# Reordering the mixing stage of a retention, convolution and expert-retrieval layer

### Which function is being tuned?

```python
y = y * lax.rsqrt(jnp.mean(y * y, axis=-1, keepdims=True) + EPS)
branch_a = (y * jax.nn.silu(g_ret)) @ w_ret_o
u = glu_a * jax.nn.sigmoid(glu_b)
u = _depthwise_conv(u, conv_w, conv_b)                       # width 31, per channel
u = jax.nn.silu(_layer_norm(u, conv_norm_g, conv_norm_b))    # over the 1024 channels
branch_b = u @ w_conv_o
merged = jax.nn.sigmoid(gate_a) * branch_a + jax.nn.sigmoid(gate_b) * branch_b
return merged @ w_out
```

### Which lines change?

It moves work between and within the units of `mix`; the arithmetic is the same.

- Order: ga, ret, gb, conv, out instead of ga, gb, conv, ret, out. The transposed gated values (`yg`) are made after ga1 instead of after conv1, and the merge happens in the conv units. SyncE's load of the three broadcast rows comes behind the load of gb0 instead of that of ret0, four units earlier in the order.
- Splits: ga0 is split in x3 and ga1 in v0, while nothing is split in v1 to v3 (before: ga0 in v2, ga1 in v3). In the conv units the merge stands between the two halves of a split.
- Context: `keep_context` stands right behind the taps of x4, ahead of the split of x1; before, it stood behind both, at the head of x0.
- Layer norm of the convolution: its mean, its variance and root and its scaling move from v1, ga0 and ga1 to v0 and v2, with the square-root table asked for in v0. The eight Silu steps are spread over ga0 to ret1 instead of standing together in ga2, and both Sigmoid steps of gate a come after them. The root of y stays in ga0, now ahead of that unit's split, with the gating (`gate_y`) right behind it instead of in ga2.

```diff
     def split_high(self, act, n):
-        if not self.is_split(n):
+        if n is None or not self.is_split(n):
             return
...

-    def split_low(self, engine, eng, n, which):
-
-        if not self.is_split(n):
+    def split_low(self, engine, eng, n, which, halves=(0, 1)):
+
+        if n is None or not self.is_split(n):
             return
-        halves = (which,) if self.kinds[n] == "both" else (0, 1)
-        for half in halves:
+        for half in (which,) if self.kinds[n] == "both" else halves:
             raw, hi, lo = self.places(n, half)
...

-MIX_ORDER = (run_of("g", 0, 3) + [("x", 4)] + run_of("x", 0, 3) + run_of("v", 0, 3) + run_of("ga", 0, 3) + run_of("gb", 0, 3) + run_of("conv", 0, 3)
-             + run_of("ret", 0, 3) + [("out", n) for n in (0, 2, 1, 3)])
+MIX_ORDER = (run_of("g", 0, 3) + [("x", 4)] + run_of("x", 0, 3) + run_of("v", 0, 3) + run_of("ga", 0, 3) + run_of("ret", 0, 3) + run_of("gb", 0, 3)
+             + run_of("conv", 0, 3) + [("out", n) for n in (0, 2, 1, 3)])

 WEIGHTS_DONE = ("x", 0)
+
+
+def split_next(name, i, n, unit):
+
+    early = {("x", 3): ("ga", 0), ("v", 0): ("ga", 1), ("v", 1): None, ("v", 2): None, ("v", 3): None}
+    if (name, i) not in early:
+        return n + 2
+    return unit[early[name, i]] if early[name, i] else None

...
     WARM = 8
+    SILU_AT = {("ga", 0): (0,), ("ga", 1): (1, 2), ("ga", 3): (3, 4), ("ret", 0): (5, 6), ("ret", 1): (7,)}

...
         t_hi, t_lo = ([w[:, b * D:(b + 1) * D].rearrange("p (k n) -> p k n", k=KT) for b in range(2)] for w in (w_hi, w_lo))
-        slot_of = {"yg": 0, "merged": 1}
+        slot_of = {"yg": 0, "merged": 0}
         y, silu_g, gate_a = (p.sb("mx_" + n, [P, D])[:] for n in ("y", "silu_g", "gate_a"))
...
                     sp.dma_start(keys[:], a["keys"]).then_inc(keys_loaded, 16)
-                if n == unit["ret", 0]:
+                if n == unit["gb", 0]:
                     sp.wait_ge(late_stored, 16)
...
                     keep_sums()
-                stream.split_high(act, n + 2)
+                stream.split_high(act, split_next(name, i, n, unit))
                 if name == "g" and i % 2:
...
                     read(s.activation(gate_a[:, at], out, ACT.Square, accum_out=y_sums[:, i:i + 1]), f"v{i}")
-                if (name, i) == ("v", 2):
+                if (name, i) == ("v", 0):

...
                     s.activation(conv_squares, cv[:], ACT.Square).then_inc(squared, 1)
-                if (name, i) == ("ga", 0):
+                    s.activation(warm[:], ones[:, 0:1], ACT.Sqrt)
+                if (name, i) == ("v", 2):
                     c_root.on_scalar(act)
+                if (name, i) == ("v", 3):
                     y_root.on_scalar(act)
+                for k in SILU_AT.get((name, i), ()):
+                    act.wait_ge(scaled, k + 1)
+                    s.activation(cv[:, k, :], cv[:, k, :], ACT.Silu, bias=conv_cols[:, 2, k:k + 1], scale=conv_cols[:, 1, k:k + 1]).then_inc(silued, 1)
                 if (name, i) == ("ga", 2):
-
-                    for k in range(KT):
-                        act.wait_ge(scaled, k + 1)
-                        s.activation(cv[:, k, :], cv[:, k, :], ACT.Silu, bias=conv_cols[:, 2, k:k + 1], scale=conv_cols[:, 1, k:k + 1]).then_inc(silued, 1)
-                if name == "ga" and i % 2:
-                    gate("ga", i // 2, gate_a, ACT.Sigmoid)
+                    turned_high("yg", 0)
+                    turned_high("yg", 1)
+                if (name, i) == ("ret", 1):
+                    gate("ga", 0, gate_a, ACT.Sigmoid)
+                    gate("ga", 1, gate_a, ACT.Sigmoid)
                 if (name, i) == ("gb", 0):
...
                     gate("gb", i // 2, gate_b, ACT.Sigmoid)
-                if (name, i) == ("conv", 1):
-                    turned_high("yg", 0)
-                    turned_high("yg", 1)
-                if (name, i) == ("ret", 2):
+                if (name, i) == ("conv", 2):
                     turned_high("merged", 0)
...

+            def take_taps(done, name, i):
+                after = done + TAPS.get((name, i), 0)
+                for w in range(done, after):
+                    convolve(nc, dve, branch, convolved, LAST_PAIR, w)
+                return after
+
+            def gate_ret(half):
+
+                at = slice(half * HALF, (half + 1) * HALF)
+                stream.wait_used(dve, unit["ret", 2 * half + 1])
+                wait_read(dve, f"ga{half:d}")
+                read(v.tensor_tensor(gate_a[:, at], bank_of(f"ret{half:d}")[:], gate_a[:, at], ALU.mult), f"ret{half:d}")
+
+            def merge(n, half):
+
+                at = slice(half * HALF, (half + 1) * HALF)
+                stream.wait_used(dve, n)
+                wait_read(dve, f"gb{half}")
+                read(v.tensor_tensor(merged[:, at], bank_of(f"conv{half}")[:], gate_b[:, at], ALU.mult), f"conv{half}")
+                wait_read(dve, f"ret{half}", f"conv{half}")
+                v.tensor_tensor(merged[:, at], merged[:, at], gate_a[:, at], ALU.add).then_inc(merged_ready, 1)
+
             def scale_out(half):
...
                 n += base
+                ahead = split_next(name, i, n, unit)
                 if (name, i) == ("out", 0):
...
                         add_shift(k)
-                if (name, i) == ("x", 0):
+                    taps_done = take_taps(taps_done, name, i)
                     for k in range(KT):
                         keep_context(k)
-                stream.split_low(v, dve, n + 2, 1)
-                for w in range(taps_done, taps_done + TAPS.get((name, i), 0)):
-                    convolve(nc, dve, branch, convolved, LAST_PAIR, w)
-                taps_done += TAPS.get((name, i), 0)
+                if (name, i) == ("ga", 0):
+                    root_y()
+                    gate_y()
+                if name == "conv" and i % 2:
+                    stream.split_low(v, dve, ahead, 1, (0,))
+                    merge(n, i // 2)
+                    stream.split_low(v, dve, ahead, 1, (1,))
+                else:
+                    stream.split_low(v, dve, ahead, 1)
+                if (name, i) != ("x", 4):
+                    taps_done = take_taps(taps_done, name, i)
                 if (name, i) == ("g", 2):
...
                         keep_z(k)
+                if (name, i) == ("v", 0):
+                    conv_centre()
                 if (name, i) == ("v", 1):
-                    conv_centre()
-                if (name, i) == ("v", 3):
                     conv_square_sums()
-                if (name, i) == ("ga", 0):
+                if (name, i) == ("v", 2):
                     conv_root()
-                    root_y()
-                if (name, i) == ("ga", 1):
                     conv_scale()
                 if (name, i) == ("ga", 2):
-                    gate_y()
-                if (name, i) == ("gb", 0):
+                    turned_low("yg", 0)
+                    turned_low("yg", 1)
+                if (name, i) in (("ret", 2), ("gb", 0)):
+                    gate_ret(i == 0)
+                if (name, i) == ("gb", 1):
                     dve.wait_ge(u_high, 1)
                     v.tensor_tensor(t_lo[1], cv[:], f32(t_hi[1]), ALU.subtract).then_inc(u_low, 1)
-                if name == "conv" and i % 2:
-                    half = slice(i // 2 * HALF, (i // 2 + 1) * HALF)
-                    stream.wait_used(dve, n)
-                    wait_read(dve, f"gb{i // 2}")
-                    read(v.tensor_tensor(merged[:, half], bank_of(f"conv{i // 2}")[:], gate_b[:, half], ALU.mult), f"conv{i // 2}")
-                if (name, i) == ("conv", 1):
-                    turned_low("yg", 0)
-                    turned_low("yg", 1)
-                if name == "ret" and i % 2:
-                    half = slice(i // 2 * HALF, (i // 2 + 1) * HALF)
-                    stream.wait_used(dve, n)
-                    wait_read(dve, f"ga{i // 2}")
-                    read(v.tensor_tensor(gate_a[:, half], bank_of(f"ret{i // 2}")[:], gate_a[:, half], ALU.mult), f"ret{i // 2}")
-                    wait_read(dve, f"ret{i // 2}", f"conv{i // 2}")
-                    v.tensor_tensor(merged[:, half], merged[:, half], gate_a[:, half], ALU.add).then_inc(merged_ready, 1)
-                if (name, i) == ("ret", 2):
+                if (name, i) == ("conv", 2):
                     turned_low("merged", 0)
...
                         wait_bank(pe, f"{name}{i // 2}")
-                    x_hi, x_lo = {"ret": (t_hi[0], t_lo[0]), "conv": (t_hi[1], t_lo[1]), "out": (t_hi[1], t_lo[1])}.get(name, (own_hi, own_lo))
+                    x_hi, x_lo = {"ret": (t_hi[0], t_lo[0]), "conv": (t_hi[1], t_lo[1]), "out": (t_hi[0], t_lo[0])}.get(name, (own_hi, own_lo))
                     if (name, i) == ("ga", 0):
...
                         project_unit(nc, pe, stream, n, bank_of(f"{name}{i // 2}")[:], x_hi, x_lo, slice(0, P), i % 2)
-                if (name, i) == ("v", 1):
```

(7 more changed lines are left out.)

### What did one profiled run look like?

How to read it: one execution, slowest core, us unless ns; L and a number is a source line. 1 busy time by engine, 2 the same in 40 slices (tenths; PEclk the granted TensorE clock), 3 DMA queues, 4 the chain that set the end, 5 groups by cost and what they waited for, 6 DMA issues and landing times. The chain is left out here.

```text
span 872.9 us, 7927 instructions; the slowest of 8 cores (863.2 to 872.9 us)
## 1 busy us (share of the span) xinstructions
PE 688.1 (79%) x2656; PEld 427.6 (49%) x2656; DVE 571.0 (65%) x1400; ACT 214.8 (25%) x411; POOL 217.7 (25%) x187
## 2 busy tenths in 40 slices
PE   6889995899999799979982986767677676676664
PEld 1268894688885588758661332324242322222221
DVE  1365359989884757579749776666666576655554
ACT  2365201212114510588622020202020201000001
POOL 0011220626151000000004443333333243333320
PEclk9999998899999999999996999999999999989998
DMA  8993657555546931589947999999999999999994
GB/s 276 342 297 108 186 163 235 210 184 197 210 188 208 336 158 49 193 287 316 339 183 261 332 345 343 336 328 336 344 343 321 341 343 340 333 338 342 344 329 166
DMA packets 37497, 236.36 MB, mean 271 GB/s; under 512 B 6224, under 2 KB 6608, under 8 KB 10960
## 3 DMA queue, kind: packets, MB, share of 16 engines
q0 software_dynamic: 19008, 134.23, 45.1%
q1 hardware_dynamic: 17296, 96.38, 32.7%
q10 hardware_dynamic: 1152, 5.24, 1.9%
HBM read 235.29 MB, written 0.54 MB: 270 GB/s over the span
## 5 line engine op out<-in xcount | busy, mean ns | idle before, releaser
L1794 PE MATMUL pr_acc<-pr_row,pr_diagonal 128*128 128x512 f32 x512 | 257.2, 632 | 121.6 <-DVE pr_diagonal L1731 117.9
L1580 POOL DMA_INDIRECT pr_row<-in_experts,pr_expert x124 | 136.9, 1104 | 416.5 <-PE pr_acc L1794 209.3
L1794 PEld LDWEIGHTS pr_acc<-pr_row,pr_diagonal 128*128 128x128 f32 x512 | 90.1, 194 | 285.0 <-DVE pr_diagonal L1731 212.4
L1721 DVE SCALAR_TENSOR_TENSOR pr_row<-pr_row,h 128x1024 f32<-128x1024 f32 x128 | 156.7, 1224 | 101.1 <-DMA pr_row<-in_experts,pr_expert 100.8
L1564 ACT ACTIVATE pr_acts<-pr_dots 128x1 f32<-128x1 f32 x128 | 25.9, 203 | 305.9 <-DVE pr_row L1721 305.9
L1731 DVE TENSOR_SCALAR pr_diagonal<-ident,pr_acts,pr_gates 128x128 f32<-128x128 f32 x128 | 49.0, 383 | 35.0 <-ACT pr_acts L1564 34.8
L349 DVE SCALAR_TENSOR_TENSOR conv<-padded,taps,conv 128x128 f32<-128x128 f32 x240 | 68.5, 366 | 0.0
L269 PE MATMUL at_k_bank<-h_hi,st_hi 128*128 128x512 f32 x128 | 53.2, 416 | 7.7 <-DVE at_tmp L668 6.4
L689 DVE SCALAR_TENSOR_TENSOR st_raw<-st_raw,c_row 128x1024 f32<-128x1024 f32 x32 | 49.2, 1587 | 10.4 <-DMA st_raw<-in_w_mod_late 10.4
L270 PE MATMUL at_k_bank<-h_lo,st_hi 128*128 128x512 f32 x128 | 51.5, 402 | 0.0
L271 PE MATMUL at_k_bank<-h_hi,st_lo 128*128 128x512 f32 x128 | 51.4, 401 | 0.0
(11 more groups left out here) (294 smaller groups left out, 993.5 us busy)
## 6 DMA issues: line engine op xcount, KB each, us to landing
st_raw<-in_w_mod_late SPq DMA_DIRECT2D x16, 1024.0 KB, 7.1
mod_space<-in_w_mod SPq DMA_DIRECT2D x8, 1024.0 KB, 17.0
st_raw<-in_w_glu SPq DMA_DIRECT2D x8, 1024.0 KB, 6.5
st_raw<-in_w_query SPq DMA_DIRECT2D x5, 1024.0 KB, 13.3
st_raw<-in_w_k SPq DMA_DIRECT2D x4, 1024.0 KB, 6.6
st_raw<-in_w_q SPq DMA_DIRECT2D x4, 1024.0 KB, 6.5
st_raw<-in_w_g SPq DMA_DIRECT2D x4, 1024.0 KB, 6.3
st_raw<-in_w_conv_o SPq DMA_DIRECT2D x4, 1024.0 KB, 9.1
```

Of the source, the lines that this page charges most:

```text
L1580: nc.gpsimd.indirect_dma_start(rows[at % RING], None, a["experts"], bass.IndirectOffsetOnAxis(ap=expert[:, ORDER[at]:ORDER[at] + 1], axis= ...
L1721: v.scalar_tensor_tensor(out=u, in0=u, scalar=1.0, in1=h2[:], op0=ALU.mult, op1=ALU.mult, accum_out=dots[:, slot:slot + 1]).then_inc(dotte ...
L1794: nc.tensor.matmul(acc[half][:], diagonal[at % DIAGONALS][:], rows[at % RING][:, D + half * HALF:D + (half + 1) * HALF], start=(at == 0), ...
```

### How fast was the old version?

| what | value |
|---|---|
| median of three runs (range) | 875.35 us (873.89 to 876.23) |
| profiled execution, its own time | 874.76 us |
| its span on the slowest core (core 2) | 872.9 us |
| spans of the 8 cores | 863.2 to 872.9 us |
| busy: TensorE, VectorE, ScalarE, GpSimd | 688.1, 571.0, 214.8, 217.7 us |
| mixing stage, g to the last out unit, core 2 | about 269 to 435 us |
| first to last product of g / x / v / ga and gb | 269.6 to 282.9 / 288.0 to 350.5 / 351.1 to 361.5 / 365.0 to 396.4 us |
| first to last product of conv, ret and out | 396.9 to 434.8 us |
| clock granted to TensorE, mean of the core | 0.962 |

### Faster or slower?

Change in run time: -1.7%.

The changed kernel takes 861.15 us (median of four executions, of which three lie between 860.27 and 861.40) against 875.79 us for the kernel before, measured beside it. The ratio is 0.9831, 95% interval 0.9815 to 0.9846: 1.7% or 14.6 us faster.

A forecast was written before the change was run, and what follows sets the result against it. TensorE was taken to set the pace where the change acts, with two standstills to remove. Gains of 7 us (context banks) and 5 us (gates) sum to 12 us, giving 863.5 us, range 859 to 870.

The forecast's parts named there:

- The context banks: Ahead of the first `keep_context` step in the tokens: starting it 4.9 us sooner plus 2.1 us of slow clock, about 7 us gain.
- The gates: Gates and outputs: waits of 5.8 us and slow clock of 2.2 us, 8 us, less 3 taken back, 5 us gain.
- the waits for low parts of weights: In the gates: TensorE waits 5.8 us because roots, table loads and the eight Silu steps stand between the splits.
- new waits at ret0 and gb0: 3 us taken back: ret0 needs a split and transposed low parts, gb0's split follows Silu and two Sigmoid steps.
- The slow clock of the gates: From 384 to 397 us, 37 matmuls busy 10.20 us, priced against 0.217 us each at full clock: 2.2 us.
- The Silu steps: In the gates: the eight steps stand between the splits and help cause the 5.8 us wait; no size of their own.
- Early splits: ga0 and ga1 split early, the rest spread, credited within the gates' 8 us; no size of their own.
- The way to the other side, the DMA: Full DMA from 397 to 415 us, broadcast rows loaded earlier: waits could return 12 us and 3 more, 878 us; slower 0.03.

### Why was the prediction right, and which terms were off?

The prediction was 863.5 us, with a range of 859 to 870; 861.15 us was measured, 14.6 us less than before, where 12 were forecast.

**The main cause.** In the mixing stage TensorE stood still in two places, once for 5.4 us ahead of the first latent tokens and several times in the gates and outputs, 8.55 us in all, because VectorE's and ScalarE's programs had other long work ahead of the step that TensorE needed. Moving the reading of the context banks ahead of a split, alone, took 7.9 us off the 147.0 us between the first token product and the end of the mixing stage; the other moves, alone, took 7.0 us; together 15.0. The stages behind took 439.9 us before and 439.2 after, so the gain passed to the end whole.

**The context banks: 7 us forecast, 8.0 measured.** The forecast was 4.9 of the 5.4 us of wait and 2.1 us of slow clock behind it. With this reading moved alone the wait went whole. The slow clock, 1.2 GHz, lasted 9 to 13 matmuls at 0.20 us more each, by core, 2.2 us in the middle and 1.8 on the core that the forecast was read from. In the changed kernel 6.9 of the 8.0 us are seen, for a reason that follows under the early splits.

**The gates: 5 us forecast, 8.3 measured.** Right in the mechanism of the waits, too small in two terms, and wrong in a third.
- I counted only the waits for low parts of weights, 5.8 us. TensorE also waited 0.86 us for the variance of the convolution and twice 0.94 us for the merged values before their transposes; those waits also went. All waits of the stage were 8.55 us, not 5.8.
- I took 3 us back for new waits at ret0 and gb0. They came in these places, with 0.95 and 0.54 us, half of what I took back; with 0.59 us behind the transposes of the merged values and 0.18 for a split, 2.26 us of wait are left in all.
- The slow clock of the gates was priced at 2.2 us, as if TensorE set the pace there. It was seen for 1.3 us (0.6 of the difference is that I took 0.217 us for a matmul at full clock, from a window whose 83 instructions include short transposes, where the right figure is 0.233), and it was no cost of its own. With the context banks read early and the gates as before, two of eight cores kept the full clock behind the same standstill of 3.2 us; they waited 0.75 and 0.34 us for the next low parts instead and took the same 69.8 us. The splits set the pace of this stretch, not TensorE. That the stage gained more than forecast all the same is because the terms that were too small outweighed this one.

**The Silu steps.** That these and the table loads stood between the splits was the reason given, and with the eight Silu steps put back into one block the gates took 66.8 us for 61.5. These 5.3 us are a wait of 4.71 us where it was 0.95, less 0.5 us of other waits, and about 2.2 us of slow clock, which here was a cost: the cores with six slow matmuls took 65.8 us, the one with 14 took 67.2.

**Early splits: gain and cost.** The prediction credited them with part of the gain, without a price for where they go. With ga0 and ga1 split late again the gates took 2.3 us more, but the tokens 1.1 us less: in the changed kernel the split of ga0 falls into the last token unit, where VectorE needed its slack of 3.2 us for reading the token sums. That cost of 1.1 us ahead of the values was no step of my sum. Net, the early splits bring 1.2 us.

**The order of the units.** The prediction gave it no price of its own. With the old order and everything else changed, the first try took 4.3 us more from x to out, by one wait of 4.2 us at conv0 and the slow clock behind it; with two steps moved (the low part of the convolution's result ahead of a split, a Sigmoid behind one) it took 131.8 us against 132.0. So the new order gains nothing that can be told here. It may make the place of those two steps matter less, as the convolution's result is needed four units later; no run shows that.

**The way to the other side, the DMA.** The forecast named it as what could return all 12 us and more. It came only in a small part. The queue is full: from 373 to 418 us the DMA share is 0.99 to 1.02. In the waits of the changed kernel on its slowest core (core 2), 355 to 418 us, ScalarE waits for loads:

```profile
ACT st_hi L203 <- DMA st_raw<-in_w_out: 2.3, 2, 1.2
...
ACT st_hi L203 <- DMA weights<-in_w_conv_o: 0.6, 1, 0.6
...
ACT st_hi L203 <- DMA st_raw<-in_w_conv_o: 0.6, 1, 0.6
```

On this core these 3.5 us are met two units ahead of TensorE and do not reach it. On two others they do. On core 0 ScalarE waits 1.05 us for the last conv weights, VectorE therefore splits late and merges behind that split, and TensorE waits 1.03 us for the merged values:

```profile
397.63 2.01 ACT L203 ACTIVATE st_hi<-st_raw 128x1024 fp32r<-128x1024 f32 x2 [1.05 <-DMA st_raw<-in_w_conv_o]
398.72 1.23 DVE L216 TENSOR_TENSOR st_lo<-st_raw,st_hi 128x1024 fp32r<-128x1024 f32 x1 [0.69 <-ACT st_hi L203]
400.65 0.69 DVE L1285 TENSOR_TENSOR padded<-padded,mx_gate_a 128x512 f32<-128x512 f32 x1
401.40 0.66 PE L1383 MATMUL mx_bank<-ident,padded 128*128 128x128 f32 x4 [1.03 <-DVE padded L1285]
```

On core 5 that wait is 0.71 us. The gates of these two cores take 62.6 and 62.3 us, those of the others 61.1 to 61.6. No such load wait stands in the gates of the kernel before, so the reserve is smaller than it was. Whether the earlier load of the broadcast rows has a part in them was not tried.

What stays open: the share of the convolution's root and scaling, moved from ga to v, was not taken alone. With the Silu steps together, all other moves left the gates at 66.8 against 69.8 us, so these 3.0 us hold the root, the early splits and the merge together.

### What carries over to other kernels?

Where helpers prepare the leader's next operand in a fixed program order, look for the instruction that stands ahead of the one the leader waits for, and ask whether it has a later deadline; moving one step ahead of a split gave 8 us here, changing the order of twelve weight units none. Price a standstill with the slow clock behind it only where the helpers are far enough ahead: behind the context banks it cost 2.2 us, in the gates of the kernel before nothing, as the next splits were not ready sooner. And list all of the leader's waits in the stage before summing, also the small ones at transposes and sums. Work that is moved early costs what it displaces there: check the idle time of the engine in the unit that receives it.

### What did the hardware show beyond expectation?

The standstills of TensorE from the first token product to the last out unit, on all eight cores of all eight profiles, and what the clock did behind them (a matmul at the low clock lasts 0.63 us where it otherwise lasts 0.39 to 0.40):

| standstill, us | cores that had it | behind it |
|---|---|---|
| 5.41 to 5.42 (context banks) | 16 | low clock on all, 7 to 13 matmuls |
| 4.71 to 4.72 (Silu steps together) | 8 | low clock on all, 6 to 14 matmuls |
| 4.15 to 4.17 (first try in the old order) | 8 | low clock on all, 7 to 14 matmuls |
| 3.17 to 3.22 (kernel before; context banks alone) | 16 | low clock on 14, 6 to 14 matmuls; full clock on 2 |
| 1.65 and less | all | full clock |

Nor does the length of a standstill say at once when the slow matmuls begin. Behind 3.19 us the first matmul took its full-clock 0.50 us on core 2 of the kernel before and 0.80 us on core 3 of the one with the context banks alone; behind 4.16 us the first one took 0.47 us on one core of eight and 0.76 or 0.77 on the others. Windows right behind three standstills, of the kernel before (3.19, core 2), of the one with the Silu steps together (4.71, core 0) and of the first try in the old order (4.17, core 5):

```profile
387.00:392.00 5.00, 5.00 (x16) 3.94 (x16) 3.56 (x4) 4.99 (x6) 0.00 (x0) 0.66 0.49 162
```

```profile
366.00:371.00 5.00, 4.80 (x15) 3.90 (x16) 3.17 (x4) 2.64 (x4) 0.00 (x0) 0.69 1.03 258
```

```profile
386.00:391.00 5.00, 4.70 (x11) 3.77 (x12) 3.08 (x4) 1.06 (x1) 0.00 (x0) 0.50 0.98 344
```

The five microseconds hold 16, 15 and 11 matmuls, which at 0.233 us each need 3.7, 3.5 and 2.6 us. With 6 to 14 slow matmuls at 0.20 us more each, one and the same standstill of 4.7 us costs between 1.2 and 2.8 us of slow clock, by core, so its price is read from all cores and not from one.
